# Expert quarters among the gathers, a sooner projection in the first DeltaNet head, and another order of first loads

## The edit

1. In the mixture stage the first expert's four pieces are taken out of its `U` step. Piece k now stands behind gathers 2k and 2k+1 in all three engines' orders (a new step `V`), and pair 0 gathers high and low parts by turns, so that two gathers give what a piece needs.
2. In the first head of a DeltaNet layer, the first two eighths of the next head's projection 0 are put before the second product of the inverse instead of behind it. This projection uses bank 6 and now waits for the copies of head 0's raw projections, not for its gate; the first product into bank 5 waits for the gate.
3. The parameters come in two transfers: conditioning and bias first, the rest behind the four modulation pairs. The constants come behind the first projection unit, the tokens behind the second modulation pair; waits follow.
4. GpSimd's scaling of the residual (`scale_residual`) no longer waits until the whole next input has been made.

```diff
--- before.py
+++ after.py
@@ -93,13 +93,15 @@
 
 
 
-MOE_STEPS = [("G", 0, m) for m in range(8)]
+GATHER_ORDER = ((0, 4, 1, 5, 2, 6, 3, 7), tuple(range(8)))
+MOE_STEPS = [step for k in range(4) for step in (("G", 0, 2 * k), ("G", 0, 2 * k + 1), ("V", 0, k))]
 for _x in range(NE):
     _group, _turn = divmod(_x - 6, EPG)
     _late = _x >= 6 and _turn < 2
     if _x == 8:
         MOE_STEPS.append(("W", 1, 0))
-    MOE_STEPS.append(("U", _x // EPG, _x % EPG))
+    if _x:
+        MOE_STEPS.append(("U", _x // EPG, _x % EPG))
     if _x == 0:
         MOE_STEPS.append(("W", 0, 0))
     if _x in (4, 5):
@@ -116,7 +118,8 @@
         MOE_STEPS.append(("T", (_x - 1) // EPG, (_x - 1) % EPG))
 MOE_STEPS += [("D", 3, 2), ("T", 3, 3), ("D", 3, 3)] + [("S", 3, q) for q in range(4)]
 
-MOE_UNITS = [(j, e, part) for kind, j, e in MOE_STEPS if kind in "UD" for part in ((0, 1) if kind == "U" else (2,))]
+MOE_UNITS = [(0, 0, 0), (0, 0, 1)]
+MOE_UNITS += [(j, e, part) for kind, j, e in MOE_STEPS if kind in "UD" for part in ((0, 1) if kind == "U" else (2,))]
 
 
 PIECE = UNIT // 2
@@ -127,6 +130,16 @@
 MOE_FOLLOW, MOE_PIECE_OF = [], {}
 _open, _p = [], 0
 for _kind, _j, _e in MOE_STEPS:
+    if _kind == "V":
+        MOE_FOLLOW.append(("P", 0, 0, _p))
+        MOE_PIECE_OF["U", 0, 0, _e] = _p
+        _p += 1
+        if _e == 3:
+            _open.append(("u", 0, 0, None))
+        continue
+    if _kind == "G" and _j == 0:
+        MOE_FOLLOW.append(("g", 0, _e, None))
+        continue
     if _kind in "UD":
         for _k in range(4 if _kind == "U" else 2):
             MOE_FOLLOW.append(("P", _j, _e, _p))
@@ -515,7 +528,7 @@
         e_cnt = sb("e_cnt", [P, NG])
 
 
-        params_in, consts_in, x_in = sems("params_in consts_in x_in")
+        params_in, rest_in, consts_in, x_in = sems("params_in rest_in consts_in x_in")
         ring_full = [sem(f"ring_full{i}") for i in range(RING)]
         ring_free = sem("ring_free")
         cond_ready, h_act, h_dve, ax_ready, mod_ready = sems("cond_ready h_act h_dve ax_ready mod_ready")
@@ -656,7 +669,8 @@
 
         @block.sync
         def _(sp):
-            sp.dma_start(par[:, :], I["params"]).then_inc(params_in, 16)
+            first_params = PARAMS["ln_g"][0]
+            sp.dma_start(par[:, 0:first_params], I["params"][:, 0:first_params]).then_inc(params_in, 16)
 
             def load(src, u, cols=UNIT):
                 if u >= RING:
@@ -670,10 +684,9 @@
             for n, pair in enumerate(START_PAIRS):
                 for x in range(2):
                     load(I["w_ada"][2 * pair + x], 2 * n + x)
-                if n == 0:
-                    sp.dma_start(con[:, :], I["consts"]).then_inc(consts_in, 16)
-                if n == 2:
+                if n == 1:
                     sp.dma_start(bufx[:, :, :], I["x"]).then_inc(x_in, 16)
+            sp.dma_start(par[:, first_params:PARAM_COLS], I["params"][:, first_params:PARAM_COLS]).then_inc(rest_in, 16)
             for l, kind in enumerate(KINDS):
                 u0, uo = unit_at["mix", l], unit_at["out", l]
                 if kind == "gdn":
@@ -681,6 +694,8 @@
                     for n, (what, h, k) in enumerate(order):
                         if what == "w":
                             load(I["gdn_w_in"][li_of[l] * 2 * H + 2 * h + k], u0 + n)
+                            if l == 0 and n == 0:
+                                sp.dma_start(con[:, :], I["consts"]).then_inc(consts_in, 16)
                         else:
                             load(I["w_ada"][2 * ADA_AT["head", l] + 4 * h + k], u0 + n)
                     for k in range(4):
@@ -823,7 +838,9 @@
                 nn = li_of[l] * H + n
                 if k0 == 0:
                     landed(pe, u)
-                    if m == 0:
+                    if m == 0 and n == 1:
+                        pe.wait_ge(raw_in, nn * 3)
+                    elif m == 0:
                         pe.wait_ge(z_in, nn)
                     elif n:
                         pe.wait_ge(raw_in, nn * 3 + m)
@@ -852,6 +869,7 @@
                               start=(kt < 4), stop=(kt >= 4))
                 last.then_inc(ab_mm, 1)
                 head_proj(l, 0, 0, 0, 2)
+                pe.wait_ge(consts_in, 16)
                 pe.wait_ge(ab_act, 2 * li + 1)
                 for t in range(TT):
                     last = mm(ps[:, 2, 32 * t:32 * t + 32], lnt[:, 0, P * t:P * t + P], C("fold_ab"), start=True, stop=True)
@@ -1010,10 +1028,13 @@
 
                 if h:
                     pe.wait_ge(s_done, hh * 10)
+                if h == 0:
+                    head_proj(l, n, 0, 0, 2)
                 pe.wait_ge(inv_x, hh * X_STEPS + X_AT["ndt"])
                 product(hh, 1)
                 if more:
-                    head_proj(l, n, 0, 0, 2)
+                    if h:
+                        head_proj(l, n, 0, 0, 2)
                     decay_rows(l, n, 0)
                 v_tokens(l, h)
 
@@ -1111,6 +1132,8 @@
 
                 def qe(r):
 
+                    if r == 0 and h == 0:
+                        pe.wait_ge(z_in, hh + 1)
                     for d in range(2):
                         s = SCAN[r, d]
                         mm(ps[:, 5, s.c0:s.c0 + CHUNK], g_state[:, s.seg, d, :],
@@ -1433,18 +1456,18 @@
                       lambda h, kt: m_v[:, h // 2 % 2, kt, P * (h % 2):P * (h % 2) + P], fill, lambda p: None)
 
 
-            def gather_piece(l, pair, m):
-
-                at = 16 * l + 8 * pair + m
-                half, q = divmod(m, 4)
-                if m == 0:
+            def gather_piece(l, pair, n):
+
+                at = 16 * l + 8 * pair + n
+                half, q = divmod(GATHER_ORDER[pair][n], 4)
+                if n == 0:
                     pe.wait_ge(F["pick"], 2 * l + pair + 1)
                     pe.wait_ge(tk_hi, 2 * TT * (l + 1))
-                if m == 4:
+                if n == GATHER_ORDER[pair].index(4):
                     pe.wait_ge(tk_lo, 2 * TT * (l + 1))
-                if m >= 2:
+                if n >= 2:
                     pe.wait_ge(F["ga_ev"], at - 1)
-                out = ps[:, 5 + q % 2, :].rearrange("p (g f c) -> p g f c", g=2, f=2)
+                out = ps[:, 5 + n % 2, :].rearrange("p (g f c) -> p g f c", g=2, f=2)
                 for f in range(2):
                     ft = 2 * q + f
                     for t in range(TT):
@@ -1628,6 +1651,9 @@
                         gather_piece(l, j, e)
                     elif kind == "W":
                         pair_weights(l, j, comb)
+                    elif kind == "V":
+                        pe.wait_ge(F["ga_ev"], 16 * l + 2 * e + 2)
+                        gate_up(F, MOE_PIECES * l + e, e, HS_OF[0], 0, e)
                     elif kind == "U":
                         if e == 0 and j % 2 == 0:
                             pe.wait_ge(F["ga_ev"], 16 * l + 8 * (j // 2) + 8)
@@ -1656,7 +1682,7 @@
             for n in range(4):
                 for x in range(2):
                     ada_unit(n, 2 * n + x, x, START_BANKS[n % 2])
-            pe.wait_ge(consts_in, 16)
+            pe.wait_ge(rest_in, 16)
             for l, kind in enumerate(KINDS):
                 {"gdn": gdn, "gqa": gqa, "mla": mla}[kind](l)
                 layer_norm(2 * l, bufh, bufo, lambda k: pe.wait_ge(r_ready, KT * l + k + 1),
@@ -2056,13 +2082,13 @@
                 sweep(l, lambda n: m_root[:, n % TT:n % TT + 1], fill, lambda p: None)
 
 
-            def gathered_piece(l, pair, m):
-                at = 16 * l + 8 * pair + m
-                half, q = divmod(m, 4)
+            def gathered_piece(l, pair, n):
+                at = 16 * l + 8 * pair + n
+                half, q = divmod(GATHER_ORDER[pair][n], 4)
                 act.wait_ge(F["ga"], at + 1)
                 slots = e_hs[:, 0:2] if pair == 0 else e_hs[:, 0:3:2]
                 copy(slots[:, :, half, 2 * q:2 * q + 2, :].rearrange("p g f c -> p g (f c)"),
-                     ps[:, 5 + q % 2, :].rearrange("p (g c) -> p g c", g=2)).then_inc(F["ga_ev"], 1)
+                     ps[:, 5 + n % 2, :].rearrange("p (g c) -> p g c", g=2)).then_inc(F["ga_ev"], 1)
 
             def gathered_block(n):
                 for half in range(2):
@@ -2171,9 +2197,10 @@
             act.wait_ge(x_in, 16)
             act.wait_ge(mod_ready, 2)
             first_modulated(0, 4)
-            act.wait_ge(consts_in, 16)
             act.wait_ge(mod_ready, 4)
             first_modulated(4, H_ACT)
+            act.wait_ge(rest_in, 16)
+            act.wait_ge(consts_in, 16)
             for l, kind in enumerate(KINDS):
                 {"gdn": gdn, "gqa": gqa, "mla": mla}[kind](l)
                 layer_norm(2 * l, bufh, bufo, ("mid", l) if l + 1 < DEPTH else None)
@@ -2902,12 +2929,13 @@
             v.wait()
             for n in range(4):
                 ada_add(START_PAIRS[n], 2 * n + 1, n, START_BANKS[n % 2])
-            dve.wait_ge(consts_in, 16)
             for l, kind in enumerate(KINDS):
                 if l == 0:
```

(5 more changed lines are left out.)

## What the kernel has to compute

```python
for l in range(DEPTH):
    kind, li = l % N_MIXERS, l // N_MIXERS
    m_p = jnp.split(cond_ctx @ w_ada[l] + b_ada[l], 6, axis=-1)
    ...
    hp = _modulate(xp, m_p[0], m_p[1])
    ...
    xp = _layer_norm(ALPHA * xp + (1 + m_p[2])[:, None] * op, ln_mix_g[l], ln_mix_b[l])
    ...
    fp = _moe(_modulate(xp, m_p[3], m_p[4]), *moe_w)
    ...
    xp = _layer_norm(ALPHA * xp + (1 + m_p[5])[:, None] * fp, ln_ffn_g[l], ln_ffn_b[l])

def _gdn_mixer(h, s0, w_in, conv_w, a_log, dt_bias, norm_g, w_out):
    ...
    proj = h @ w_in
    qkv = jax.nn.silu(_short_conv(proj[..., :GDN_QKV], conv_w))
    ...
    o_f, s_f = _chunk_gated_delta(qf, kf, vf, g[:, :, 0], beta[:, :, 0], s0f[:, 0])
    ...
    o = _rms_norm(o, norm_g) * jax.nn.silu(z)
    out = o.reshape(B, N, GDN_HEADS * GDN_DV) @ w_out

def _moe(h, router_w, router_b, w_gate, w_up, w_down):
    ...
    hid = jax.nn.silu(jnp.einsum("td,edf->tef", t, w_gate)) * jnp.einsum("td,edf->tef", t, w_up)
    out = jnp.einsum("tef,efd->td", hid * combine[..., None], w_down)
```

## Baseline

| | |
|---|---|
| median of 3 runs | 2210.88 us (2209.02 to 2216.32) |
| profiled execution, its own time | 2213.71 us |
| span of its profile | 2211.9 us |
| busy: TensorE (PE) | 2038.2 us, 92% |
| busy: VectorE (DVE) | 1339.1 us, 61% |
| busy: ScalarE (ACT) | 1034.5 us, 47% |
| busy: GpSimd (POOL) | 244.0 us, 11% |
| TensorE on the chain that ended last | 77% of the span |
| VectorE and ScalarE on that chain | 13% and 5% |
| transfers, mean over the span | 172 GB/s |

### One profiled run, no edit

The page is one execution under the profiler, slowest core; times in us unless marked ns, Lnnn a source line. Parts: engine busy times, 40 slices in busy tenths (PEclk is TensorE's granted clock), DMA queues, the critical chain, the costliest instruction groups (busy, mean ns, idle before and its releaser), DMA issues.

```text
span 2211.9 us, 44967 instructions
## 1 busy us (share of the span) xinstructions
PE 2038.2 (92%) x18880; PEld 1420.3 (64%) x18881; DVE 1339.1 (61%) x2625; ACT 1034.5 (47%) x1783; POOL 244.0 (11%) x363
## 2 busy tenths in 40 slices
PE   6999999898998999899899998998899999988996
PEld 3566666557775665677666665776466666647774
DVE  2566655437896341689722325898656666437896
ACT  3344444226774341576523315765444454226773
POOL 0432222110001000100010001000322232100000
PEclk9999999998999999899999998999999999889998
DMA  9234343345895444488643443887311121025880
GB/s 378 95 131 173 121 151 148 142 153 186 284 318 203 164 173 163 145 310 297 236 151 142 152 172 131 309 303 267 117 45 64 45 69 64 26 79 181 281 299 29
DMA packets 56768, 381.22 MB, mean 172 GB/s; under 512 B 6384, under 2 KB 10480, under 8 KB 12000
## 3 DMA queue, kind: packets, MB, share of 16 engines
q1 hardware_dynamic: 51552, 373.00, 47.2%
q10 hardware_dynamic: 4608, 4.20, 0.5%
q0 software_dynamic: 384, 0.89, 0.1%
HBM read 373.96 MB, written 4.10 MB: 171 GB/s over the span
## 4 chain that ended last, share of the span: by engine, by line
PE 77%; DVE 13%; ACT 5%; issue 3%; DMA 1%; SPq 0%; ACTq 0%; DVEq 0%
PE ps L834 15%; PE ps L1495 6%; PE ps L1499 5%; PE ps L1498 5%; DVE e_wlo L2806 5%; PE ps L786 4%; PE ps L762 4%; PE ps L742 3%; PE ps L974 3%; PE ps L1282 3%; DVE bufx L2824 2%; PE ps L797 2%; ACT e_whi L1675 2%; PE ps L1451 2%; PE ps L1383 2%
## 5 line engine op out<-in xcount | busy, mean ns | idle before, releaser
L2806 DVE TENSOR_TENSOR e_wlo<-ring,e_whi 128x1024 fp32r<-128x1024 f32 x384 | 456.0, 1220 | 94.6 <-ACT e_whi L1675 79.2
L1675 ACT ACTIVATE e_whi<-ring 128x1024 fp32r<-128x1024 f32 x384 | 402.9, 1060 | 120.4 <-PE ps L1499 117.2
L834 PE MATMUL ps<-bufh,ring 128*128 128x384 f32 x1024 | 394.7, 507 | 6.9 <-ACT bufo L1731 4.7
L834 PEld LDWEIGHTS ps<-bufh,ring 128*128 128x128 f32 x1024 | 177.3, 192 | 98.3 <-issue 23.3
L1495 PE MATMUL ps<-e_whi,e_hs 128*128 128x512 f32 x512 | 210.7, 412 | 28.3 <-DVE e_wlo L2806 24.8
L1675 ACT ACTIVATE scratch<-ps 128x384 f32<-128x384 f32 (+6 forms) x311 | 109.1, 368 | 220.5 <-PE ps L834 52.4
L1499 PE MATMUL ps<-e_whi,e_hs 128*128 128x512 f32 x512 | 200.8, 392 | 0.0
L1498 PE MATMUL ps<-e_wlo,e_hs 128*128 128x512 f32 x512 | 199.9, 390 | 0.0
L2935 POOL TENSOR_SCALAR bufx<-bufo,x_gb 128x384 f32<-128x384 f32 x56 | 36.2, 661 | 1104.3 <-DVE bufh L2252 1104.3
L1495 PEld LDWEIGHTS ps<-e_whi,e_hs 128*128 128x128 f32 x512 | 96.0, 188 | 69.2 <-ACT e_whi L1675 41.8
L2338 DVE SCALAR_TENSOR_TENSOR scratch<-scratch,par 128x386 f32<-128x386 f32 x192 | 128.4, 669 | 4.8
(11 more groups left out here) (312 smaller groups left out, 3525.1 us busy)
## 6 DMA issues: line engine op xcount, KB each, us to landing
ring<-in_moe SPq DMA_DIRECT2D x192, 1024.0 KB, 4.9
ring<-in_w_ada SPq DMA_DIRECT2D x96, 1024.0 KB, 6.8
ring<-in_gdn_w_in SPq DMA_DIRECT2D x32, 1024.0 KB, 6.6
ring<-in_gdn_w_out SPq DMA_DIRECT2D x8, 1024.0 KB, 4.8
ring<-in_gqa_w_in SPq DMA_DIRECT2D x6, 1024.0 KB, 4.8
ring<-in_gqa_w_out SPq DMA_DIRECT2D x4, 1024.0 KB, 6.7
ring<-in_mla_w_out SPq DMA_DIRECT2D x4, 1024.0 KB, 7.8
ring<-in_mla_w_in SPq DMA_DIRECT2D x3, 1024.0 KB, 4.9
```

The lines of the kernel that those rows point to most:

```text
L834: last = mm(ps[:, head_bank(n, m), 0:T], w[:, m % 2, kt, :], bufh[:, kt, :], start=(kt == 0), stop=(kt == KT - 1))
L1675: return op(out, in_, ACT.Copy, **kw)
L2806: return tt_(e_wlo[:, b, :], w, e_whi[:, b, :].bitcast(F32), ALU.subtract)
```

## Expected

Where the change acts, TensorE waits for transfers at the start, the gate in first DeltaNet heads, and gathers and splits at mixture heads. Sum: 2210.9 - 2.5 - 7.4 + 45 = 2246 us, range 2228 to 2264.

## Measured

Run time went up by 2.7%.

| | before | after |
|---|---|---|
| median | 2210.1 us | 2271.97 us (4 runs, 2265.6 to 2275.61) |
| ratio | 1 | 1.0271, 95% interval 1.0238 to 1.0304 |
| profiled execution, its span | 2211.9 us | 2267.2 us |
| TensorE busy | 2038.2 us, 92% | 2054.4 us, 91% |
| idle before the first products on `e_whi`, put down to the low split | 24.8 us | 78.2 us |

The kernel is 61.9 us slower where 35 us was forecast, and outside the stated range. The instructions are nearly the same in number (44967 and 44962). The costliest groups of the page after, two of them: operation, count, then busy time and mean ns of one, then the idle time before them and what ended it.

The account below looks back on a forecast made before the run.

Parts of the forecast that it names:

- The loop's length: Head of each mixture layer: each quarter of the first expert waits for a closed loop, 6.1 us a turn; 45 us lost.
- The waits: Each turn at the mixture head: TensorE waits for a copy (0.69 us), high split (1.05) and low split (1.18).
- The products and gathers: TensorE's part of a turn at the mixture head: two gathers 1.76 us, six products 1.40 us.
- a lower clock in the gaps: TensorE in the new gaps: a lower granted clock may cost some microseconds more, not in the sum.
- VectorE's late start: Mixture head: VectorE begins splitting only at 921.98, so the first quarter ends near 924.7.
- The start: Kernel start: the constants (3.7 us) leave the modulation's path but still hold the first gate sums; 2.5 us gained.
- The first DeltaNet head: First head, two DeltaNet layers: a product no longer sits behind a projection waiting for the gate; 3.7 us each, 7.4 gained.
- GpSimd's earlier scaling: GpSimd's scaling of the residual, started sooner, may cost some microseconds beside VectorE; not in the sum.

## Afterwards

### Why the prediction had the direction and the mechanism, and not the size

**The main cause.** The change made the first expert of each mixture layer a closed loop over three engines. TensorE does two gathers, ScalarE copies them and only then rounds the piece to its high part, VectorE takes the low part, TensorE does the quarter's six products, and the next two gathers stand behind those in TensorE's order. From the first gather to the pair weights a layer took 14.7 to 15.9 us before and 32.7 to 33.8 us after, which is 72.2 us more in four layers. With this part alone undone the kernel took 2187.9 us, against 2272.0 with it and 2210.4 before; the kernel before with this part alone took 2291.8, against 2212.0 beside it. With TensorE's order as the change has it, but three pieces split ahead of the copies and the fourth behind the fourth copy, the kernel took 2214.5: in layer 1 a turn fell from 7.5 us or more to 3.8, and TensorE's idle time before three of four quarters from 2.98 to 0.69.

**The loop's length was forecast at 6.1 us a turn; in layer 1 it took 7.5 to 8.4.** This is the step that failed, a term mis-sized: 45 us forecast for the four mixture stages, 72.2 measured between first gather and pair weights and 5.5 behind them. The waits were right (copy, high split and low split together 2.92 us forecast, 2.98 us idle measured). The products and gathers were priced by rows at the full clock, 1.40 us for six products and 1.76 for the twelve gather products of a turn. In the loop TensorE idles 2.98 us of every turn; the granted clock of the stretch was 0.65, against 0.81 for it before, most of the products started 0.43 us apart instead of 0.23 (the lower of the two clock levels, 1.2 GHz, instead of 2.4), and where all of them did, six took 2.7 us and the twelve of the gathers 2.76. With ten added products of constants in each gap, and the loop unchanged, they started 0.23 us apart again, a turn took 6.05 us and the stretch 27.1 us in layer 1, where the forecast has 27.2 (15.9 before and 11.3 more). The kernel took 2234.9 us. So 37 us hang on the clock: 25.2 in the four stretches (133.5 against 108.3), 8.6 behind them (677.53 against 668.95), and the rest elsewhere. The forecast named a lower clock in the gaps as "some more" and put no number on it, although the trace of the kernel before had one. Its timeline shows the first twelve gather products, behind an idle time of 4.24 us:

```profile
915.94 2.90 PE L1451 MATMUL ps<-e_pick,e_hi 128*128 128x256 f32 x12 [4.24 <-issue]
```

They took 2.90 us, and twelve of the later ones 1.76. The Trainium skill, "TensorE: Matmul & The Clock Gate", section "HAM oscillation — how this bites in real kernels", describes a kernel whose bursts of products alternate with waits and which starts again throttled after each wait. The trace agrees in part: the granted clock was 0.65 with the gaps open and 0.89 with them filled, but only nine of the sixteen quarters began at the lower clock (a first product of 0.76 or 0.77 us, against 0.47 at the full one).

**VectorE's late start was right.** The forecast had its first low split begin 6.0 us behind the first gather, as in the kernel before. VectorE leaves the skipped branch for crowded groups late and reached that split in layer 1 at 930.66, 6.0 us behind, after 3.39 us in its own queue; the first quarter began 7.38 us behind the first gather, where the forecast has the same to a tenth. It also accounts for most of what the kernel with three pieces split ahead still takes above the one without the mixture part, 26.5 us: its first quarters wait 4.08 to 4.49 us in each layer, 17.5 in all, and products at the lower clock follow.

**The start was forecast at 2.5 us and gave 2.3.** The constants' transfer was to leave the path of the modulation and to hold up only the first gate sums. The last modulation unit came 5.0 us sooner, but the constants now land behind one projection unit, and the transposes of the keys, which stand just ahead of the first inverse, began at 61.71 instead of 64.03 us.

**The first DeltaNet head was forecast at 3.7 us and gave 3.8 and 3.7** in layers 0 and 3, from those transposes to the inverse's last product on its 32x32 blocks. As forecast, a product no longer stands behind a projection that waits for the gate.

**GpSimd's earlier scaling was forecast as a possible cost and is a gain.** With GpSimd's wait for the whole next input removed, its scaling does slow VectorE beside it, as feared: six operations of the norm took 2.71 instead of 1.82 us. But it no longer runs beside the routing that follows, whose small operations on 12 and 24 columns took up to 0.61 us before and 0.17 to 0.18 after. In the kernel with only the start and the first heads changed, from the norm's sums to the first gather four layers took 137.5 us; with the wait removed as well they took 131.6. In layer 3 an operation on 48 columns in the gates' chain took 3.06 us beside GpSimd's fills before and 0.19 after. The stretch from the norm's sums to the key transposes took 46.9 us with the wait and 45.5 without it. (The kernel before took 48.5; there the products behind that operation ran at the lower clock too, eight of them in 1.55 us instead of 1.07.) By these traces the wait is worth 5.9 + 1.4 = 7.3 us. The medians, 2187.9 us without it and 2197.8 with it, differ by 9.9, but their intervals overlap, so the size is less sure than the operations' own times. The Trainium skill, "SBUF — State Buffer", section "Who interferes with whom", has VectorE and GpSimd share one pair of ports, which an operation holds until its end; a VectorE operation with two inputs in SBUF contends for it with a GpSimd operation that reads SBUF. The first of the routing's small operations, with both inputs in SBUF, took 0.58 us beside GpSimd's scaling and 0.18 without it, which agrees.

**Part of the remaining gain is the clock of one execution, not the change.** Outside the mixture stages the trace after is 22.4 us shorter where 9.9 was forecast. The start and the first heads gave 9.8 of it, the routing 5.7 and layer 3's stretch to the key transposes 3.0; smaller differences take back about 1. Another 5.0 lie in layer 3's last scan and the output projection behind it, which the change does not touch: groups of four products there took 1.12 us before and 0.66 after. The windows view of it, first of the kernel before, then of the kernel before with the mixture part alone:

```profile
1918.54:1970.96 52.42, 50.45 (x195) 32.45 (x186) 14.26 (x38) 3.25 (x9) 1.56 (x4) 0.84 0.19 63
```

```profile
1983.93:2029.98 46.05, 43.85 (x196) 27.60 (x187) 14.24 (x38) 3.15 (x9) 1.56 (x4) 1.00 0.21 72
```

With none of the three other parts in the kernel the stretch took 46.05 us at a granted clock of 1.00, so these 5 us cannot be put down to them. Why the clock was 0.84 there in the profiled execution of the kernel before stays open. The medians have a gain of 22.5 us for the three parts (2210.4 to 2187.9), of which the start, the heads and GpSimd's scaling account for about 17; the rest stays open.

By the spans, then, the forecast had 33 us too little of loss in the mixture stages (77.7 against 45) and 12.5 us too little of gain elsewhere (22.4 against 9.9). The second partly hid the first: with the gaps filled the kernel took 2234.9 us, near the forecast of 2246 less these 12.5.

### What to carry to other kernels

When work is cut into pieces and interleaved, write out the order of every engine side by side: a piece whose preparation stands behind a copy of the same turn turns a pipeline into a loop, and the sum of the loop is its price. Preparation that depends on nothing in the loop belongs ahead of it. Price TensorE's part of a loop with idle time in it by rows at the lower clock; if the idle time can't be removed, idle products in the gap can be cheaper than the gap.

### What was not expected of the hardware

- In turns of 7.5 to 8.4 us with 2.98 us of idle time, the granted clock of layer 1's stretch was 0.65. 160 added products, whose results nobody reads, made the kernel 37 us faster.
- A VectorE operation on 48 columns took 3.06 us instead of 0.19 beside GpSimd's fills of 1.37, 0.73 and 1.07 us. GpSimd is busy for only 11% of the span, and what it ran beside VectorE still lengthened the chain of the gates.
